# Reading TensorE's results four places of the weight stream behind it, and softmax units of 14 places

### What is the reference?

```python
h = _rms(x, norm1_g)
proj = h @ w_in                      # conv b/c/v, fq, fk, fv, f_logit, mq, gate_logit
y_conv = conv_bg * _causal_dwconv(conv_cg * conv_v, conv_w)
o_conv = y_conv @ w_conv_out
fq, fk = _rms(fq, fox_q_g), _rms(fk, fox_k_g)          # per head of 128, 8 heads
log_f = log_sigmoid(f_logit + b_f)
o_fox = _forgetting_attention(fq, fk, fv, log_f) @ w_fox_out
o_mem = _memory_attention(mq, mem, mem_norm_g, w_mem_kv, mem_q_g, mem_k_g) @ w_mem_out   # 4 heads of 256
g = sigmoid(gate_logit)
merged = g[0] * o_conv + g[1] * o_fox + g[2] * o_mem
x = x + merged @ w_out
h2 = _rms(x, norm2_g)
x = x + square(relu(h2 @ w_up)) @ w_down
```

### What does the change do?

Blocks are copied out four places behind their last product and taken four places behind their turning (three before, and still three for `wo` and for `proj` from 8 on, apart from the exceptions that the tables name). The steps of the norms and of the softmax units that read what TensorE made move back by one or two places, and a unit spans 14 places in place of 12. No operation and no wait is added or taken out.

```diff
--- before.py
+++ after.py
@@ -124,30 +124,37 @@
 
 NORM_AT, EVAC_AT, TURN_AT, TAKE_AT = [], [], [], []
 
+
+def ahead(what):
+    kind, c = what
+    return 3 if kind == "wo" or kind == "proj" and c >= 8 else 4
+
+
+
 TAKE_LATER = {("proj", 10): 2, ("proj", 11): 1, ("wo", 3): 1}
 
 EVAC_LATER = {("proj", 11): 2, ("wo", 3): 2}
 for g, (b, t) in enumerate(GROUPS):
     kind = ORDER[b][0]
-    evac = END[b] + EVAC_LATER.get(ORDER[b], 3)
+    evac = END[b] + EVAC_LATER.get(ORDER[b], ahead(ORDER[b]))
     if kind in ("mk", "fk"):
         evac = max(evac, (MEM_SUM if kind == "mk" else X_SUM) + 5)
     if g >= STAGES:
         evac = max(evac, TURN_AT[g - STAGES] + 2)
     turn = max(evac + (5 if b in KEYS else 0), TAKE_AT[g - 2] if g >= 2 else 0, TURN_AT[-1] if g else 0)
-    take = turn + TAKE_LATER.get(ORDER[b], 3)
+    take = turn + TAKE_LATER.get(ORDER[b], ahead(ORDER[b]))
     if g in NORMS:
         take = max(take, NORM_AT[-1] + 8 if NORM_AT else 0, F_SLOT + 12 if kind == "fq" else 0)
         NORM_AT.append(take)
     EVAC_AT.append(evac)
     TURN_AT.append(turn)
     TAKE_AT.append(take)
-EVACUATED_AT = [EVAC_AT[GR[bt]] if bt in GR else END[bt[0]] + 3 for bt in EVACS]
+EVACUATED_AT = [EVAC_AT[GR[bt]] if bt in GR else END[bt[0]] + 4 for bt in EVACS]
 LAST_SLOT = max(TAKE_AT) + 3
 
 CONV_AT = [max(TAKE_AT[GR[AT["cb", c], 0]], TAKE_AT[GR[AT["cv", c], 0]]) + 1 for c in range(CW // COLS)]
 
-UNITS, UNIT_SLOTS, UNIT_STEP = 6, 12, 7
+UNITS, UNIT_SLOTS, UNIT_STEP = 6, 14, 7
 
 
 def unit_blocks(u):
@@ -164,7 +171,7 @@
 UNIT_AT = []
 for u in range(UNITS):
     k, q, v, _ = unit_blocks(u)
-    at = max(TAKE_AT[GR[k, 1]], NORM_AT[NORMS.index(GR[q, 0])] + 6, EVACUATED_AT[EV[v, 1]] - 9,
+    at = max(TAKE_AT[GR[k, 1]], NORM_AT[NORMS.index(GR[q, 0])] + 8, EVACUATED_AT[EV[v, 1]] - 10,
              F_SLOT + 11 if u >= 2 else 0)
     if u:
         at = max(at, UNIT_AT[-1] + UNIT_STEP)
@@ -535,7 +542,7 @@
                     attn = attn_bank(u)
                     scores = (attn[0:T, :] if u < 2 else prob[:].rearrange("p h m -> p (h m)")).rearrange(
                         "p (h m) -> p h m", h=2)
-                    if n == s + 4:
+                    if n == s + 5:
                         act.wait_ge(max_ready, u + 1)
                         if u:
 
@@ -548,7 +555,7 @@
                         for i in range(2):
                             ins = act.activation(prob[:, i], prob[:, i], ACT.Copy, scale=row_inv[0:T, i:i + 1])
                         ins.then_inc(prob_ready, 1)
-                    if n == s + 9:
+                    if n == s + 10:
                         act.wait_ge(prob_turned, u + 1)
                         if u:
 
@@ -596,7 +603,7 @@
                     small_root(RMS_2)
                 f_events(n)
                 for i, at in enumerate(NORM_AT):
-                    if n == at + 4:
+                    if n == at + 5:
                         norm_sqrt(i)
                 for i, b in enumerate(KEYS):
                     if n == EVAC_AT[GR[b, 1]] + 3:
@@ -813,7 +820,7 @@
                 for u, s in enumerate(UNIT_AT):
                     attn = attn_bank(u)
                     scores = attn[0:T, :].rearrange("p (h m) -> p h m", h=2)
-                    if n == s + 2:
+                    if n == s + 4:
                         dve.wait_ge(scored, u + 1)
                         if u:
 
@@ -914,10 +921,10 @@
                 e = END[AT["wo", 3]]
                 f_events(n)
                 for i, at in enumerate(NORM_AT):
-                    if n == at + 2:
+                    if n == at + 4:
                         norm_variance(i)
-                    if at + 4 <= n < at + 7:
-                        norm_scale(i, n - at - 4)
+                    if at + 5 <= n < at + 8:
+                        norm_scale(i, n - at - 5)
                 for i, b in enumerate(KEYS):
                     if n == EVAC_AT[GR[b, 1]] + 1:
                         key_variance(i)
```

### Where does the old version spend its time?

How to read it: one execution, slowest core, us unless ns; L and a number is a source line. 1 busy time by engine, 2 the same in 40 slices (tenths; PEclk the granted TensorE clock), 3 DMA queues, 4 the chain that set the end, 5 groups by cost and what they waited for, 6 DMA issues and landing times.

```text
span 863.3 us, 11959 instructions; the slowest of 8 cores (849.2 to 863.3 us)
## 1 busy us (share of the span) xinstructions
PE 749.1 (87%) x3316; PEld 552.6 (64%) x3316; DVE 715.3 (83%) x823; ACT 638.4 (74%) x807; POOL 0.2 (0%) x4
## 2 busy tenths in 40 slices
PE   3699999999899999999999868778787788777776
PEld 2467687887688878877778655556555455444443
DVE  4888788799997688997779899899888788888685
ACT  3866778879896698987677676667777667766665
POOL 0000000000000000000000000000000000000000
PEclk9999999999999999999999999979999999999999
DMA  8999999999999899999999999999999999999995
GB/s 246 315 318 299 339 329 335 339 309 310 321 292 321 273 316 342 340 300 299 293 308 336 342 343 337 330 310 328 339 348 345 324 335 347 343 320 342 341 299 174
DMA packets 41823, 274.67 MB, mean 318 GB/s; under 512 B 4640, under 2 KB 5024, under 8 KB 9888
## 3 DMA queue, kind: packets, MB, share of 16 engines
q1 hardware_dynamic: 41760, 273.92, 96.2%
HBM read 273.64 MB, written 0.26 MB: 317 GB/s over the span
## 4 chain that ended last, share of the span: by engine, by line
PE 47%; DMA 33%; DVE 9%; ACT 5%; issue 4%; SPq 1%; DVEq 0%; ACTq 0%
DMA raw<-in_w 33%; PE bank L1019 12%; PE bank L1020 11%; DVE wlo L645 7%; PE bank L985 6%; PE bank L987 5%; PE bank L986 5%; ACT whi L411 4%; PE bank L1040 3%; DVE parts L682 1%; PE bank L1125 1%; PE bank L1105 1%; PE bank L1106 1%; PE bank L992 1%; SPq L383 0%
## 5 line engine op out<-in xcount | busy, mean ns | idle before, releaser
L645 DVE TENSOR_TENSOR wlo<-raw,whi 128x1024 fp32r<-128x1024 f32 x498 | 583.7, 1220 | 95.8 <-ACT whi L411 91.5
L411 ACT ACTIVATE whi<-raw 128x1024 fp32r<-128x1024 f32 x498 | 498.6, 1053 | 175.4 <-DMA raw<-in_w 173.0
L1019 PE MATMUL bank<-whi,h_parts 128*128 128x512 f32 x256 | 112.4, 439 | 39.8 <-DVE wlo L645 39.5
L1019 PE MATMUL bank<-whi,own_parts 128*128 128x512 f32 x288 | 117.4, 408 | 3.3 <-DVE wlo L645 3.3
L1020 PE MATMUL bank<-wlo,own_parts 128*128 128x512 f32 x288 | 114.1, 396 | 0.0
L985 PE MATMUL bank<-whi,parts 128*128 128x512 f32 x256 | 101.3, 396 | 6.0 <-DVE wlo L645 4.4
L1020 PE MATMUL bank<-wlo,h_parts 128*128 128x512 f32 x256 | 103.7, 405 | 0.0
L1019 PEld LDWEIGHTS bank<-whi,h_parts 128*128 128x128 f32 x256 | 49.9, 195 | 83.0 <-issue 75.6
L987 PE MATMUL bank<-wlo,parts 128*128 128x512 f32 x256 | 99.9, 390 | 0.0
L986 PE MATMUL bank<-whi,parts 128*128 128x512 f32 x256 | 99.8, 390 | 0.0
L1019 PE MATMUL bank<-whi,parts 128*128 128x512 f32 x128 | 56.2, 439 | 26.7 <-DVE wlo L645 21.4
(11 more groups left out here) (166 smaller groups left out, 682.5 us busy)
## 6 DMA issues: line engine op xcount, KB each, us to landing
raw<-in_w SPq DMA_DIRECT2D x249, 1024.0 KB, 11.5
raw<-in_w SPq DMA_DIRECT2D x28, 256.0 KB, 13.3
ctx_raw<-in_mem_t SPq DMA_DIRECT2D x4, 512.0 KB, 10.6
ctx_raw<-in_x_t SPq DMA_DIRECT2D x4, 512.0 KB, 8.3
own_raw<-in_own_t SPq DMA_DIRECT2D x1, 528.0 KB, 5.5
late<-in_late SPq DMA_DIRECT2D x1, 256.0 KB, 11.5
out<-out_sb SPq DMA_DIRECT2D x2, 128.0 KB, 7.0
col<-in_col SPq DMA_DIRECT2D x1, 203.0 KB, 2.5
```

The source lines that it names most:

```text
L411: act.activation(whi[:, n % HI_RING, s], raw[:, n % RING, s], ACT.Copy).then_inc(hi_ready, 1)
L645: dve.tensor_tensor(lo[:, s], src[:, s], hi[:, s].bitcast(F32), ALU.subtract).then_inc(lo_ready, 1)
L1019: pe.matmul(acc(b, 0), lhs, hi[:, kk, :], start=first, stop=False)
```

### What were the times without the change?

| | before |
|---|---|
| median of 3 runs | 864.64 us (861.95 to 866.0) |
| the profiled execution | 864.81 us |
| span of its slowest core (core 5) | 863.3 us |
| the eight cores | 849.2 to 863.3 us |
| TensorE matmul busy | 749.1 us (87%) |
| VectorE busy | 715.3 us (83%) |
| ScalarE busy | 638.4 us (74%) |
| read from HBM | 273.64 MB, 317 GB/s over the span |

### What happened to the run time?

New time over old: 1.0139, so slower.

The changed kernel is slower: the ratio of its time to the kernel before is 1.0139, with a 95% interval from 1.0079 to 1.0199, so about 12 us on 865, from executions of 876.9 and 875.5 us against three before. The profiled execution took 876.9 us (864.81 us before).

What follows compares the result with a forecast made beforehand. The prediction took TensorE as the bound from 100 to 500 us and the weight stream past 500 us. Its sum was 864.6 - 2.5 + 1 = 863.1 us, given as 863 us, range 855 to 870.

Steps and rivals of the forecast that it cites:

- Step 1: From 100 to 500 us: TensorE bounds the kernel, while ScalarE and VectorE are busy only 73 to 86 of 100 us.
- Step 2: Between 40 and 520 us: a quarter of TensorE's 10.3 us wait for VectorE's second weight part, 2.5 us, comes back.
- Step 3: At the two-piece blocks: accumulator wanted again after three pieces but emptied four places behind, costing about 1 us.
- Step 4: Takings of blocks: the prediction has no term for them and gives no size.
- The other side: Stream-bound part: raw buffers occupied one piece longer, about 3.3 us; two such lags give 870 us; slower has chance 0.18.

### Why was the prediction wrong?

The prediction was 863 us, no change that can be told, and held the time between 855 and 870 us; the changed kernel is 12 us slower (ratio 1.0139 [1.0079, 1.0199]). Below, places are numbers of the weight stream, and what places 41 to 80 took, say, is the time from TensorE's end of place 41 to that of place 80, a mean over the cores of one execution.

**The main cause.** Nothing was added; steps were moved, and three handovers now come too late for the engine that needs them. The largest part is the softmax units: the first went from place 50 to 55 and the second from 62 to 69, with their steps closer to each other (the maximum by VectorE at place 4 of the unit, the exponential by ScalarE and the sum by VectorE both at 5; before 2, 4 and 4, with the scaling by ScalarE at 6 in both). The first unit's exponential and sum now fall on place 60, where VectorE also sums a quarter of the second context, with the splitting at place 61; these take 2.0 and 1.7 us a quarter, beside 2.4 us of remainders a place. With the units alone moved so, the kernel took 1.0044 [1.0025, 1.0062] of its time, 3.8 us more, and the places 41 to 80 took 4.2 us more of the 6.1 us that they took more in the changed kernel. With the norms moved as well it was 5.2 us. ScalarE then waits for VectorE, and TensorE for both: with the units alone moved, ScalarE waited 2.9 us a core for the maximum and 1.8 us for the sum of the first unit, which it did not before. The second largest part is the copy out of the banks: moved alone, for the heavy blocks and `proj` 0 to 7, it made the ratio 1.0039 [1.0015, 1.0063], 3.4 us, and places 16 to 24 took 27.9 us in place of 25.4. The third is copying and taking of `proj` 0 to 7, which push the last takings ahead of `wo`: the places 143 to 148 took 22.8 us in place of 18.5 with these alone moved, but the ratio of 1.0022 [0.9999, 1.0044] includes no effect on the whole kernel. The two last share the copies of `proj`, so 3.8 + 3.4 + 1.9 = 9.1 us counts those twice. For the rest of the 12 us no run has a single cause: the norms add about 1 us beside the units, and places 24 to 41, where the convolution runs into the key norm, took 1.8 us more.

**Step 1, that ScalarE and VectorE have room (missed).** The prediction took their 73 to 86 us of every 100 as slack. In windows half as long, on the same core (core 5) of the kernel before, VectorE is near its limit from 200 to 250 us:

```profile
200.00:250.00 50.00, 47.37 (x225) 37.42 (x224) 48.01 (x59) 44.91 (x64) 0.00 (x0) 0.97 0.96 309
250.00:300.00 50.00, 50.00 (x258) 42.04 (x257) 37.63 (x50) 35.70 (x44) 0.00 (x0) 1.00 0.90 293
```

VectorE (third number) is busy 48.01 of 50 us and then 37.63: a mean of 86 hid a stretch of 96%. The same core after, in the same windows:

```profile
200.00:250.00 50.00, 42.76 (x183) 32.14 (x182) 44.47 (x58) 41.55 (x58) 0.00 (x0) 0.97 0.93 303
250.00:300.00 50.00, 49.66 (x252) 40.90 (x252) 38.64 (x53) 34.76 (x44) 0.00 (x0) 0.97 0.78 265
```

VectorE is less busy there (44.47), not more: ScalarE now waits for it inside a place (4.6 us for the last step of the first norm), the weights of the next pieces come later, and TensorE (first number, 47.37 to 42.76) waits for them. Of the 6.1 us at places 41 to 80, TensorE's idle time makes 4.5 (2.9 to 7.4 us). Time at the lower clock level rose there only from 4.3 to 5.1 us a core. Whether the units cost this by their place or by their smaller distances was not run apart. The traces point to both together: the second unit has the same distances where VectorE is less crowded, and ScalarE's waits of 2.9 and 1.8 us are at the first alone. In the changed kernel, where the norms have moved too, ScalarE waits 4.7 us a core at the second norm, for VectorE's last step of the first, and 1.2 us for the unit's sum; so the two waits partly stand in for each other.

**Step 2, that removed waits come back in part, 2.5 us (missed).** The waits did go: 11.6 and 3.9 us of them are not in the trace after. They had ended nothing that TensorE waited for, as the prediction itself argued for most of them. The 11.6 us lie at 371 to 448 us, inside places 80 to 128, and there TensorE was idle for 0.1 of 155.8 us before: nothing was left to come back, and those places took 155.9 us after. ScalarE runs into the next wait for TensorE, at the ring of four rounded pieces (12.0 us on core 5, 1.8 before).

**Step 3, that late copies cost 1 us, at the two-piece blocks (mis-sized, and one case overlooked).** The mechanism was right, and for those blocks the net of places 128 to 143 is even -0.9 us, as the waits replace waits for weights. But heavy blocks have only one pair of banks, and the second one begins three places behind the end of the first. That handover, at place 19, made places 16 to 24 take 28.8 us in place of 25.4 (25.8 when only the copies were put back). The next pair, wanted again four places behind, at place 34, cost 0.8 us of waiting a core. One core shows it as a wait of 4.88 us, with products at 0.63 in place of 0.39 us after it. The Trainium skill, page "TensorE: Matmul & The Clock Gate", section "What's actually happening", names 1.2 GHz for an idle TensorE and 2.4 GHz for a busy one. The traces of both kernels agree: their records give shares of 0.5 and 1.0 of full speed and nothing between.

**Step 4, that a block's taking has nobody waiting (missed without a word).** The prediction counted the banks and not the takings. A turning waits for the taking two blocks before, so the later takings of `proj` 6 and 7 move that of `proj` 8 from place 143 to 144, the place where the first product of `wo` needs it. Places 143 to 148 took 5.4 us more in the changed kernel, of which 2.2 came back by 160. TensorE waited there 6.8 us a core for the merged result (2.6 before), in place of waits for weights (2.7 before, none after), so its idle time grew by only 1.9 us; the other 3.5 us went to products at the lower clock level, at which it spent 10.2 us of these places (1.7 before).

**The other side, as the prediction drew it (did not occur).** It put a slower outcome down to raw buffers held longer in the stream-bound half, with thinner transfers. That half did not lose: places 160 to 255 took 293.2 us against 295.7. Of the 13.7 us lost between places 16 and 160, 11.3 lie before place 80.

### What carries over to other kernels?

Where engines run in order through a software pipeline, the distance of a reading step behind the product has two ends: far enough that the reader does not wait, and near enough that what it frees (a bank, a turning buffer, an operand of the next layer) is free when the producer comes back for it. Count the places until each is wanted again before moving a step, and follow the rules that derive later places from it. And read slack in windows as short as the stretch where the work is bunched: 86 of 100 us was 96% and then 75%.

### What did the runs show that was not expected?

A wait of 2 to 5 us of TensorE in a stretch where it was otherwise busy was followed by a record of 3.4 us at a granted clock of 0.5 on four cores of the changed kernel (cores 0, 1, 2 and 6, beginning at 93.5 to 99.2 us), and by one of 6.8 us on core 3 (from 94.9 us). Those five had waited 1.9 to 4.9 us at place 19. The other three had waited 0.6 us or not at all and had no such record there, nor had any core of the kernel before between 45 and 220 us. On core 0 the wait was 4.88 us, and the delay against the kernel before went from 0.5 us at the end of place 18 to 7.4 us at that of place 19.

The three losses come to some 9 of the 12 us when measured apart, but undoing one in the presence of the others gained nothing: with the copies back at three places the changed kernel took 875.6 and 878.4 us, as much as without that. Places 16 to 24 had their 3.0 us back, but the same edit moved the key norm onto the convolution, and places 34 to 41 took 2.3 us more; places 148 to 255 took 2.1 us more as well, for which no run has the reason.
